# Tiled convolution in four units between the gate groups, its rows through the scratch by block of 128 channels

**Trace summary.** The page is one execution under the profiler, slowest core; times in us unless marked ns, Lnnn a source line. Parts: engine busy times, 40 slices in busy tenths (PEclk is TensorE's granted clock), DMA queues, the critical chain, the costliest instruction groups (busy, mean ns, idle before and its releaser), DMA issues.

```text
span 2124.4 us, 31548 instructions; the slowest of 8 cores (2094.1 to 2124.4 us)
## 1 busy us (share of the span) xinstructions
PE 2002.2 (94%) x10800; PEld 928.3 (44%) x10800; DVE 1388.3 (65%) x1823; ACT 1121.0 (53%) x1392; POOL 113.6 (5%) x182
## 2 busy tenths in 40 slices
PE   5989999899999999999998899998999999999995
PEld 2534445344444444444444344544444444444442
DVE  5575455765799449863775756567479952987276
ACT  2475434762677147732445752476267732875055
POOL 0000000000000000000000000000000000000005
PEclk9998889999999999999999999999999999999997
DMA  9564344535443554365553434433454246434534
GB/s 189 97 128 91 52 71 89 106 54 102 78 70 52 88 93 77 54 102 91 97 95 70 82 76 82 91 75 65 87 93 73 46 77 114 89 54 72 94 70 159
DMA packets 62929, 182.89 MB, mean 86 GB/s; under 512 B 5132, under 2 KB 30520, under 8 KB 51000
## 3 DMA queue, kind: packets, MB, share of 16 engines
q0 software_dynamic: 23408, 140.89, 39.8%
q1 hardware_dynamic: 39368, 39.98, 6.6%
HBM read 304.91 MB, written 16.82 MB: 151 GB/s over the span
## 4 chain that ended last, share of the span: by engine, by line
PE 79%; DVE 8%; ACT 5%; issue 4%; DMA 2%; SPq 1%; DVEq 0%; ACTq 0%
PE ps L667 29%; PE ps L373 19%; PE ps L687 14%; PE ps L499 6%; PE ps L638 6%; PE ps L715 2%; DMA scr_u<-arena 1%; DVE arena L1198 1%; PE ps L520 1%; ACT L841 1%; DVE arena L1311 1%; PE ps L758 1%; DVE arena L1446 1%; DVE arena L1108 1%; ACT arena L908 1%
## 5 line engine op out<-in xcount | busy, mean ns | idle before, releaser
L667 PE MATMUL ps<-h_sb,ws_sb 128*128 128x512 bf16 x2816 | 609.1, 379 | 0.0
L1431 DVE SCALAR_TENSOR_TENSOR arena<-arena,cv_sb 128x1024 f32<-128x1024 bf16 x352 | 433.3, 1281 | 40.6 <-ACT arena L1024 38.3
L373 PE MATMUL ps<-h_sb,ws_sb 128*128 128x512 bf16 x1792 | 429.8, 394 | 29.4 <-ACT arena L846 13.3
L667 PEld LDWEIGHTS ps<-h_sb,ws_sb 128*128 128x128 bf16 x2816 | 275.2, 98 | 332.2 <-issue 1.3
L687 PE MATMUL ps<-arena,ws_sb 128*128 128x512 bf16 x1408 | 305.2, 379 | 0.0
L789 ACT ACTIVATE arena<-x_sb 128x1024 bf16<-128x1024 f32 x88 | 92.9, 1055 | 368.9 <-DVE x_sb L1438 257.1
L373 PEld LDWEIGHTS ps<-h_sb,ws_sb 128*128 128x128 bf16 x1792 | 176.5, 100 | 245.6 <-issue 78.5
L1019 ACT ACTIVATE arena<-ps 128x1024 bf16<-128x1024 f32 x176 | 180.2, 1024 | 116.4 <-PE ps L667 111.4
L1024 ACT ACTIVATE arena<-ps,cv_sb 128x1024 f32<-128x1024 f32 x176 | 211.8, 1204 | 12.3 <-DVE arena L1407 12.3
L687 PEld LDWEIGHTS ps<-arena,ws_sb 128*128 128x128 bf16 x1408 | 137.4, 98 | 166.1 <-issue 0.8
L1508 POOL DMA_DIRECT2D ws_sb<-wpk x152 | 80.9, 535 | 1897.3 <-PE ps L373 717.2
(11 more groups left out here) (146 smaller groups left out, 1898.3 us busy)
## 6 DMA issues: line engine op xcount, KB each, us to landing
ws_sb<-wpk POOLq DMA_DIRECT2D x92, 1024.0 KB, 10.7
ws_sb<-wpk POOLq DMA_DIRECT2D x32, 704.0 KB, 8.8
ws_sb<-wpk POOLq DMA_DIRECT2D x16, 768.0 KB, 9.6
x_sb<-xT SPq DMA_DIRECT2D x32, 256.0 KB, 9.8
outT<-arena SPq DMA_DIRECT2D x32, 256.0 KB, 2.8
ws_sb<-wpk POOLq DMA_DIRECT2D x12, 512.0 KB, 8.2
arena<-scr_rs SPq DMA_DIRECT2D x11, 512.0 KB, 3.6
scr_u<-arena SPq DMA_DIRECT2D x16, 256.0 KB, 9.1
```

Source lines behind the costliest of these rows:

```text
L373: ins = e.matmul(out, w_, r_, start=i == 0, stop=i == len(pairs) - 1)
L667: ins = e.matmul(bank(2 * p + t), wv[:, kc, hs(ji)], hh[kc][t], start=kc == 0, stop=kc == 7)
L1431: e.scalar_tensor_tensor(out=ac, in0=z[:, k:k + T], scalar=cvc(l, C_FW + (gv * 22 + j) * 3 + k), in1=ac, op0=ALU.mult, op1=ALU.add).then_i ...
```

**Starting point.**

- time, median of 3 runs (range): 2108.75 us (2107.79 to 2140.02)
- profiled execution, its time / span of its slowest core: 2125.9 us / 2124.4 us
- span of the eight cores: 2094.1 to 2124.4 us
- TensorE matmul busy: 2002.2 us (94%)
- VectorE / ScalarE busy: 1388.3 us (65%) / 1121.0 us (53%)
- chain that ended last, by engine: PE 79%, DVE 8%, ACT 5%, issue 4%, DMA 2%

**Reference program.**

```python
h = rmsnorm(x, g_mix[i])
proj = h @ w_in[i]
zq, zf, zi, zog, zglu, zga, zgb = jnp.split(proj, SPLITS, axis=-1)
# mixer A, 4 heads of 128
log_f = jnp.logaddexp(jnp.log(lb), jnp.log1p(-lb) + jax.nn.log_sigmoid(zf))
k_in = -jnp.expm1(log_f)
q = jax.nn.silu(zq)
o = hgrn2_recurrence(q, k_in, zi, log_f)
o = rmsnorm(o, hg_norm_g[i]) * jax.nn.silu(zog)
y_a = o @ w_br_a[i]
# mixer B, 512 channels
u = zglu + b_glu[i]
u = u[..., :512] * jax.nn.sigmoid(u[..., 512:])
u = causal_dwconv(u, conv_w[i], conv_b[i])          # depthwise, 31 taps
u = jax.nn.silu(layernorm(u, ln_g[i], ln_b[i]))
y_b = u @ w_br_b[i]
```

**Change tried.** The convolution of a stage is cut into four units, one for each block of 128 channels, and TensorE's order is f0, unit 0, q0, unit 1, og0, f1, unit 2, q1, unit 3, og1. A unit waits for the halo, the read-back and the taps of its own block alone, and the banks keep their places. The scratch is written and read by block instead of by pair. VectorE now does the logarithm's scan of gate 0 (dve_log) before it empties the banks of unit 0 (dve_z). ScalarE's order is as before: it works off f0, q0 and og0, then the logarithm of gate 0. pe_glu, the gate groups from n = 2 on and all else keep their order.

```diff
--- before.py
+++ after.py
@@ -117,6 +117,7 @@
 LAYER += [("ffn", ("wd", cb, kh), 2816) for cb in range(4) for kh in range(2)]
 LAYER += [("ple", ("pg", 0), 4096), ("ple", ("pp",), 2048), ("ple", ("pg", 1), 4096)]
 GBANK = gate_banks()
+CONVGATE = [("g", 0, "f"), ("c", 0), ("g", 0, "q"), ("c", 1), ("g", 0, "og"), ("g", 1, "f"), ("c", 2), ("g", 1, "q"), ("c", 3), ("g", 1, "og")]
 ORDER = rec_order()
 FBANK = {k: 5 + (i + 1) % 3 for i, k in enumerate(k for k in ORDER if k[0] in ("gb", "brb"))}
 BRANCH = [("bra", 0), ("bra", 1)]
@@ -301,8 +302,8 @@
         s_kvm, s_wtap = sem("kvm"), sem("wtap")
         s_glub, s_glua, s_sg, s_uh, s_u, s_halo, s_tap, s_conv, s_z32 = (
             sem("glub"), sem("glua"), sem("sg"), sem("uh"), sem("u"), sem("halo"), sem("tap"), sem("conv"), sem("z32"))
-        s_uout, s_vout, s_unf = ([sem("%s%d" % (n, i)) for i in range(2)] for n in ("uout", "vout", "unf"))
-        s_fold = [sem("fold%d" % i) for i in range(4)]
+        s_vout, s_unf = ([sem("%s%d" % (n, i)) for i in range(2)] for n in ("vout", "unf"))
+        s_uout, s_fold = ([sem("%s%d" % (n, i)) for i in range(4)] for n in ("uout", "fold"))
         s_zb, s_zsq, s_lnm, s_lnq, s_mt, s_mt2, s_var, s_vln, s_vt2, s_cen, s_nrm, s_ucf = (
             sem("zb"), sem("zsq"), sem("lnm"), sem("lnq"), sem("mt"), sem("mt2"), sem("var"), sem("vln"), sem("vinv"), sem("cen"), sem("nrm"), sem("ucf"))
         s_ga, s_bra, s_gb, s_brb, s_sa, s_sbg, s_t1, s_t2, s_y = (
@@ -407,22 +408,21 @@
             ins.then_inc(s_asum.h, s_asum.tick((st, i)))
             emptied[6] = s_aln, st
 
-        def pe_gate(e, st, n):
+        def pe_gate(e, st, n, nm):
             l, kind, hf = st
             hd, t = n // 2, n % 2
-            key = (l, hf, "h", hd)
-            if t == 0:
-                e.wait_ge(*w_in(key))
-            for i, nm in enumerate(("f", "q", "og")):
-                b = GBANK[n, nm]
-                wv = wview(key, 8, 128, i * 1024)
+            b = GBANK[n, nm]
+            if nm in ("f", "q", "og"):
+                key = (l, hf, "h", hd)
+                if t == 0 and nm == "f":
+                    e.wait_ge(*w_in(key))
+                wv = wview(key, 8, 128, ("f", "q", "og").index(nm) * 1024)
                 e.wait_ge(*last(b))
                 group(e, bank(b), [(wv[:, kc, :], hh[kc][t]) for kc in range(8)]).then_inc(s_gate.h, s_gate.tick((st, n, nm)))
                 emptied[b] = {"f": s_tanh, "q": s_siluq, "og": s_siluo}[nm], (st, n)
-            w_used[key] = s_gate, (st, n, "og")
-            key = (l, hf, "v")
-            for c in VCHUNK[n]:
-                b = GBANK[n, c]
+                w_used[key] = s_gate, (st, n, nm)
+            else:
+                key, c = (l, hf, "v"), nm
                 if c == 0:
                     e.wait_ge(*w_in(key))
                 e.wait_ge(*last(b))
@@ -501,28 +501,24 @@
                     emptied[b] = free, (st, cc, t)
                     w_used[key] = s_, (st, cc, t)
 
-        def pe_conv(e, st, h):
-
-            e.wait_ge(s_halo.h, s_halo.at((st, "in", 2 * h + 1)))
-            for cc in (2 * h, 2 * h + 1):
-                e.wait_ge(s_fold[cc].h, s_fold[cc].at((st, NT - 1)))
-            for b in range(8 * h // NT, 8 * (h + 1) // NT):
-                w = b // 2
-                banks = [4 + i if NT == 4 else 4 + w % 2 * 2 + i for i in range(NT)]
-                if b % 2 == 0:
-                    for k in banks:
-                        e.wait_ge(*last(k))
-                e.wait_ge(s_tap.h, s_tap.at((st, (b * NT + NT - 1) // 4)))
+        def pe_conv(e, st, w):
+
+            banks = [4 + w % 2 * 2 + i for i in range(NT)]
+            e.wait_ge(s_halo.h, s_halo.at((st, "in", w)))
+            e.wait_ge(s_fold[w].h, s_fold[w].at((st, NT - 1)))
+            e.wait_ge(s_tap.h, s_tap.at((st, w)))
+            for k in banks:
+                e.wait_ge(*last(k))
+            for b in (2 * w, 2 * w + 1):
                 for L in range(9):
                     for i in range(NT):
                         for j in range(NT):
                             m, ri, rj = b * NT + j, slice(i * TR, (i + 1) * TR), slice(j * TR, (j + 1) * TR)
                             ins = e.matmul(bank(banks[i])[rj, b % 2 * 256:b % 2 * 256 + 256], tap[m][ri, L, :], uf[ri, m, 8 - L:264 - L],
                                            start=L == 0, stop=L == 8)
-                if b % 2:
-                    ins.then_inc(s_conv.h, s_conv.tick((st, w)))
-                    for i, k in enumerate(banks):
-                        emptied[k] = s_z32, (st, 2 * w + i // 2 if NT == 4 else w)
+            ins.then_inc(s_conv.h, s_conv.tick((st, w)))
+            for k in banks:
+                emptied[k] = s_z32, (st, w)
 
         def pe_stat(e, st):
 
@@ -594,13 +590,17 @@
                 pe_glu(e, st, cc)
                 if cc == 0 and before(st):
                     pe_sums(e, before(st), 1)
-            for i in range(2):
-                pe_gate(e, st, i)
-                pe_conv(e, st, i)
-            pe_gate(e, st, 2)
+            for what, *a in CONVGATE:
+                if what == "g":
+                    pe_gate(e, st, *a)
+                else:
+                    pe_conv(e, st, *a)
+            for nm in ["f", "q", "og"] + VCHUNK[2]:
+                pe_gate(e, st, 2, nm)
             pe_stat(e, st)
             for n in range(3, 8):
-                pe_gate(e, st, n)
+                for nm in ["f", "q", "og"] + VCHUNK[n]:
+                    pe_gate(e, st, n, nm)
             for what, *a in ORDER:
                 if what == "keys":
                     pe_keys(e, st, *a)
@@ -1303,7 +1303,7 @@
 
         def dve_zb(e, st, i):
             e.wait_ge(s_z32.h, s_z32.at((st, i)))
-            e.wait_ge(s_uout[i // 2].h, s_uout[i // 2].at((st, NT - 1)))
+            e.wait_ge(s_uout[i].h, s_uout[i].at((st, NT - 1)))
             e.tensor_copy(out=zb4[i], in_=z4[i]).then_inc(s_zb.h, s_zb.tick((st, i)))
 
         def dve_lnorm(e, st, i):
@@ -1330,10 +1330,10 @@
             dve_gate1(e, st, 0)
             if hf == 0:
                 dve_halo(e, st, 0)
+            dve_log(e, st, 0)
             dve_z(e, st, 0)
+            dve_zb(e, st, 0)
             dve_z(e, st, 1)
-            dve_log(e, st, 0)
-            dve_zb(e, st, 0)
             dve_zb(e, st, 1)
             dve_decay(e, st, 0)
             if hf == 0:
@@ -1531,16 +1531,17 @@
 
         def sp_layouts(e, st):
 
-            for i in range(2):
-                e.wait_ge(s_u.h, s_u.at((st, 2 * i + 1, 1)))
+            for cc in range(4):
+                e.wait_ge(s_u.h, s_u.at((st, cc, 1)))
                 for k in range(NT):
-                    e.dma_start(out=scr_u[i, k].rearrange("k q p f -> p k q f"), in_=u4[k * TR:k * TR + TR, 2 * i:2 * i + 2]).then_inc(
-                        s_uout[i].h, s_uout[i].tick((st, k), 16))
-                e.wait_ge(s_uout[i].h, s_uout[i].at((st, NT - 1)))
-                for cc in (2 * i, 2 * i + 1):
-                    for k in range(NT):
-                        e.dma_start(out=uf[k * TR:k * TR + TR, 4 * cc:4 * cc + 4, 8:264], in_=scr_u[i, k, cc % 2].rearrange("q (c m) f -> (q c) (m f)", m=4)).then_inc(
-                            s_fold[cc].h, s_fold[cc].tick((st, k), 16))
+                    e.dma_start(out=scr_u[cc // 2, k, cc % 2].rearrange("q p f -> p q f"), in_=u4[k * TR:k * TR + TR, cc]).then_inc(
+                        s_uout[cc].h, s_uout[cc].tick((st, k), 16))
+                e.wait_ge(s_uout[cc].h, s_uout[cc].at((st, NT - 1)))
+                if cc == 0 and before(st):
+                    e.wait_ge(s_rsout[before(st)[2]].h, s_rsout[before(st)[2]].at(before(st)))
+                for k in range(NT):
+                    e.dma_start(out=uf[k * TR:k * TR + TR, 4 * cc:4 * cc + 4, 8:264], in_=scr_u[cc // 2, k, cc % 2].rearrange("q (c m) f -> (q c) (m f)", m=4)).then_inc(
+                        s_fold[cc].h, s_fold[cc].tick((st, k), 16))
             for i in range(2):
                 e.wait_ge(s_ucf.h, s_ucf.at((st, 8 * i + 7)))
                 for k in range(NT):
```

**Forecast.** TensorE was taken to bound the kernel between the GLU projections and gate 2. New waits of 18.5 us plus 3 us of remaining issue, minus 16.0 us of old stalls, gave +5.5 us: 2114 us, likely 2102 to 2126.

**Effect.** The edit cost 0.88% of the run time.

| | before | after |
|---|---|---|
| ratio of the times (95% interval) | 1 | 1.0088 (1.0046 to 1.0129) |
| lowest time | 2106.07 us | 2121.82 us |
| profiled execution, span of the slowest core | 2124.4 us | 2125.8 us |
| spans of the eight cores | 2094.1 to 2124.4 us | 2117.6 to 2125.8 us |
| TensorE busy on that core | 2002.2 us | 1989.6 us |

The change makes the kernel slower by 0.88% of 2109 us, about 18.6 us. The ratio leaves out executions with a whole die at a lower clock, which the plain median of 2147.41 us does not, but of the changed kernel it keeps five at about 2148 us, in which two cores of a die were granted 0.96, beside nine of 2121.8 to 2127.3 us. The lowest times lie 15.8 us apart.

The account below looks back on a forecast made before the run.

Parts of the forecast that it names:

- The wait itself: TensorE before unit 2, waiting for dve_z behind the scan of gate 0: 4.6 us a stage, 18.5 us in four.
- What the wait costs: Unit 2's wait in the sum: 18.5 us of TensorE standing still in four stages, with the matmuls themselves unchanged.
- way to a slowdown of 2%: 18.5 us come, 11.5 us of issue stay, matmuls behind stalls run at a lower clock: over 2% slower, chance 0.03.
- The 4.5 us of waiting for the read-back should go: TensorE's wait for the second pair's read-back, 4.5 us in four stages, goes because each block's rows leave once done.
- The pauses without a cause: TensorE's issue stalls inside and behind the convolution, 8.2 and 3.3 us: perhaps 3 of 11.5 us stay.
- All but the wait: In the four stages, 3 us of issue stay of the 16.0 us TensorE stood still before.
- Nothing is given back later: Gate 2 and the statistics follow as much later, so nothing of the 18.5 us wait is given back.

**Why the prediction was wrong: the wait was seen, the slow matmuls behind it were not in the sum, and two credits were too large.**

The change cuts the convolution into four units between the projections of the first two gates, sends its rows through the scratch by block, and has VectorE do the scan of gate 0 before it empties the banks of unit 0. The forecast was 2114 us, 5.5 us more than before, with 2126 us as the upper end. Measured was a ratio of 1.0088 (1.0046 to 1.0129), about 18.6 us more (15.8 us between the lowest times): the right direction and well over double the size.

The main cause of the loss is one wait in each of the four mixer stages. Unit 2 needs the two banks of unit 0; VectorE frees them only after the scan of gate 0; the scan needs ScalarE's logarithm, which stands behind the third projection, og0; and og0 now comes after unit 1. With VectorE's old order put back, and nothing else, the changed kernel took 0.9944 of the time before (0.9924 to 0.9963): the order costs 0.0144 of 2109 us, some 30 us (26 us between the lowest times), and without it the rest of the change is a gain of 12 us. With og0 one unit earlier the wait fell from 4.74 to 2.54 us and the ratio to 0.9989. The same VectorE order in the kernel before gave 1.0009 (0.9998 to 1.0020): it takes both changes of order together.

Step by step:

- **The wait itself**, forecast as 4.6 us a stage and 18.5 us in all: right. The trace after has 19.3 us in four waits.
- **What the wait costs** was put into the sum as its idle time alone. This is the term that was mis-sized most: 18.5 us forecast, about 28 us measured. Behind a wait of 4.74 us (layer 0, half 1) the granted clock was 0.50 of full speed, and unit 2 took 4.05 us where units 1 and 3 took 2.17 us; the projection behind it took 2.33 instead of 1.90 us. That is 1.88 and 0.43 us, 2.3 us in this stage. Over the four stages the stretches of TensorE that hold the changed order are 139.8 us with the wait and 111.7 us with VectorE's old order, mean of eight cores: 28.1 us, of which 19.3 us are idle, so that some 9 us are slow matmuls. The prediction named the lower clock only in its way to a slowdown of 2%.
- **The 4.5 us of waiting for the read-back should go**, as a block's rows leave for the scratch as soon as it is done: wrong. In the mean of the eight cores this wait was 5.7 us before, 4.5 us of it in the last three stages, and is 5.6 us after, all in the first. There, where the DMA engines were 88% busy, a block's store took 17.7 us to land, and the next block's store, ready 6.8 us after the first had gone out, stood in the queue behind the load that waited for it. Unit 1 then waited 6.07 us. With the scratch by pair again, and the two new orders kept, the first stage was 35.0 instead of 41.0 us, but the other three 102.7 instead of 98.8 us, and the kernel at 1.0078 (1.0054 to 1.0102): by block or by pair is not the main cause.
- **The pauses without a cause**, 11.5 us before, of which 3 were to stay because bursts of convolution would be half as long: the right way, but too large a credit. The 11.5 us were those of core 0 alone, the slowest; core 4 had 4.4 us in its two long ones. In the mean of the eight cores they went from 6.4 to 0.8 us. They have a companion in the traces: each of the 23 pauses of over 0.6 us in the stretches before, over all cores, ends 1.3 to 1.9 us after a packet of 16 KB has landed on the queue that the profile calls instruction. That speaks for TensorE waiting for its code; no run here tests it. Shorter bursts alone are not all of it, as with the scratch by pair pauses of 2.1 to 4.3 us stood on four cores.
- **All but the wait**, 3 - 16.0 = -13 us in the sum: close in the kernel's time, and partly by luck. With VectorE's old order the kernel took 12 us less than before, but its stretches explain 7.0 us of that (111.7 for 118.7 us, mean of eight cores). The rest was not taken apart; the mean over the cores of their spans fell by 8.8 us in the executions that the ratio compares, so part of it is that the slowest core lies closer to the others.
- **Nothing is given back later**: right. The wait for ScalarE in the gate groups behind is 19.6 us before and after.

Put together, the stretches grew by 21.1 us where 5.5 us were forecast. Of the difference, 7.6 us are slower matmuls (over and above those that followed the pauses before), 4.4 us the read-back, 2.9 us the pauses, and 0.8 us the wait itself.

The trace before already had a price for a pause. In layer 1, half 0 of core 0 the convolution stood still for 4.11 us, and the 24 projection matmuls next to it took 6.98 us behind the pause and 5.35 us ahead of it (start us, duration us, engine, line):

```profile
1113.44 5.35 PE L373 MATMUL ps<-h_sb,ws_sb 128*128 128x512 bf16 x24
...
1129.55 0.53 PE L520 MATMUL ps<-arena 64*64 64x256 bf16 x9 [4.11 <-issue]
1130.01 6.98 PE L373 MATMUL ps<-h_sb,ws_sb 128*128 128x512 bf16 x24
```

The Trainium skill, page "TensorE: Matmul & The Clock Gate", section "HAM oscillation — how this bites in real kernels", describes a kernel whose bursts of matmuls each start at the lower clock because a wait stands before them. The trace agrees: 0.50 granted in the burst behind the 4.74 us wait, 1.00 in the same burst with VectorE's old order and no wait.

**What to carry to other kernels.**

A wait of TensorE of several us is to be priced with the matmuls behind it: look in the trace of the kernel before for a pause of like length and compare the rows behind it with their like. When work is moved on one engine, follow what frees the buffers on the others: here a bias addition, ready to run, stood in program order behind a scan that hung on a projection which had been moved back, and exchanging them turned a loss of 0.9% into a gain of 0.6%. A credit for waits that have no cause shown should be read from several cores.

**What was not expected of the hardware.**

With og0 one unit earlier, unit 2 of layer 0, half 1 came behind a wait of some 2.54 us on all eight cores. Whether the clock fell differed between the cores of one execution: on core 6 the 72 matmuls behind the wait took 3.78 us at a granted clock of 0.54, on core 0 2.17 us at 1.00, and four cores showed a stretch no longer than the wait explains. In the changed kernel, a pair of stores of one block of 128 channels landed within 17.7 us in the first stage, at 88% DMA share, and within 3.2 us in the second, at 37% (issues at 301.43 and 304.61):

```profile
301.43 1.28 SPq L1537 DMA_DIRECT2D scr_u<-arena  x2
...
304.61 1.18 SPq L1543 DMA_DIRECT2D arena<-scr_u  x2
```
